# First stage of a hybrid attention layer: 256 instead of 516 weight columns, with the angles on GpSimd and identity products on TensorE

## The edit

The first stage of TensorE multiplies only the 256 columns that all tokens need. The 260 own index columns have a buffer (oraw) of their own, are loaded in two pieces behind x slices 5 and 6, rounded by ScalarE and split by VectorE after the x slices, and multiplied in one go after the sums of squares. The sums have 64 columns instead of 128 and lie in other banks. The angles move from VectorE, after the slices, to GpSimd, between slices 4 and 7, with other instructions for the rounding and the absolute value. The gains are loaded from ScalarE's queue. TensorE does 7 products of the identity by a tile of ones before slice 0, and 6 and 3 more before slice 1; nothing reads their result. Three hunks with declarations and one added wait are left out here.

```diff
@@ -161,6 +161,8 @@
 TIE_STEPS = 6
 ROPE_CALLS = 4
+BUSY_PRODUCTS = (7, 6, 3)
+ROUNDING = 1.5 * 2.0 ** 23
 
...
@@ -279,6 +281,7 @@
         xraw = at("xraw", [P, NX, SEQ], F32, G)
         fraw = at("fraw", [P, NX, FIRSTW], F32, G + 16 * K)
+        oraw = at("oraw", [P, KT, FIRSTW - KEYW], F32, G + 16 * K + NX * FIRSTW * 4)
         ka = at("ka", [P, TA, WIDTH], F32, G)
...
@@ -383,7 +387,6 @@
         @block.sync
         def _(sp):
-            sp.dma_start(gains[:, :], cols).then_inc(s_cols, 16)
             for k in range(KT):
...
@@ -393,11 +396,14 @@
 
                     sp.dma_start(xraw[:, 0, 0:512], xt[:, 0, 0:512]).then_inc(s_x0, 16)
-                sp.dma_start(fraw[:, k % NX, :], wfirst[:, k, :]).then_inc(s_wf[k % NX], 16)
+                sp.dma_start(fraw[:, k % NX, 0:KEYW], wfirst[:, k, 0:KEYW]).then_inc(s_wf[k % NX], 16)
                 if k == 0:
                     sp.dma_start(xraw[:, 0, 512:SEQ], xt[:, 0, 512:SEQ]).then_inc(s_x[0], 16)
                 else:
                     sp.dma_start(xraw[:, k % NX, :], xt[:, k, :]).then_inc(s_x[k % NX], 16)
+                if k in (KT - 3, KT - 2):
+                    n = 4 * (k - KT + 3)
+                    sp.dma_start(oraw[:, n:n + 4, :], wfirst[:, n:n + 4, KEYW:FIRSTW]).then_inc(s_oin, 16)
                 if k == NX - 1:
...
@@ -517,10 +523,54 @@
 
 
+            n_steps = [0]
+
+            def step(ins):
+                n_steps[0] += 1
+                ins.then_inc(s_pst, 1)
+                pool.wait_ge(s_pst, n_steps[0])
+
+            flat_a = [P, T + 2, HALF]
+
+            def read_positions():
+                pool.wait_ge(s_pos, 80)
+                pool.wait_ge(s_const, HALF)
+                step(g.tensor_copy(post[:, 0:T + 1], posr[:, :]))
+                for half, first in ((V_HALF, 0), (K_HALF, 1)):
+                    step(g.tensor_copy(post[half, 0:4].rearrange("p (e h) -> p e h", e=2), posn[half, :, first:4:2]))
+                step(g.tensor_copy(post[:, T + 1:T + 2], posn[:, 0, 1:2]))
+                step(g.tensor_tensor(ang[:, :, :], post[:, :].unsqueeze(2).to_broadcast(flat_a),
+                                     freq[:, :].unsqueeze(1).to_broadcast(flat_a), ALU.mult))
+
+            def whole_turns():
+                step(g.tensor_scalar(turns[:, :, :], ang[:, :, :], 1.0 / (2 * math.pi), ROUNDING, ALU.mult, ALU.add))
+                step(g.tensor_scalar(turns[:, :, :], turns[:, :, :], ROUNDING, None, ALU.subtract))
+
+                c1 = 6.28125
+                c2 = float(np.float32(np.round((2 * math.pi - c1) * 2 ** 20) / 2 ** 20))
+                c3 = 2 * math.pi - c1 - c2
+                for part in (c1, c2, c3):
+                    step(g.tensor_scalar(ang2[:, :, :], turns[:, :, :], part, None, ALU.mult))
+                    step(g.tensor_tensor(ang[:, :, :], ang[:, :, :], ang2[:, :, :], ALU.subtract))
+
+            def both_angles():
+                top = float(np.float32(3.1415925))
+                step(g.tensor_scalar(ang[:, :, :], ang[:, :, :], top, -top, ALU.min, ALU.max))
+                step(g.tensor_scalar(ang2[:, :, :], ang[:, :, :], 0.0, None, ALU.max))
+                step(g.tensor_scalar(turns[:, :, :], ang[:, :, :], 0.0, None, ALU.min))
+                step(g.tensor_tensor(ang2[:, :, :], ang2[:, :, :], turns[:, :, :], ALU.subtract))
+                g.tensor_scalar(ang2[:, :, :], ang2[:, :, :], -1.0, math.pi / 2, ALU.mult, ALU.add).then_inc(s_ang, 1)
+
             for k in range(KT):
                 pool.wait_ge(s_fhi, k + 1)
-                g.tensor_tensor(flo[:, k, :], fraw[:, k % NX, :], fhi[:, k, :].bitcast(F32), ALU.subtract)\
-                    .then_inc(s_flo, 1)
+                g.tensor_tensor(flo[:, k, 0:KEYW], fraw[:, k % NX, 0:KEYW], fhi[:, k, 0:KEYW].bitcast(F32),
+                                ALU.subtract).then_inc(s_flo, 1)
+                if k == 4:
+                    read_positions()
+                elif k == 5:
+                    whole_turns()
+                elif k == 6:
+                    both_angles()
 
...
@@ -621,6 +672,7 @@
 
 
+            a.dma_start(gains[:, :], cols).then_inc(s_cols, 16)
             act.wait_ge(s_const, HALF)
...
@@ -628,7 +680,7 @@
                 def first_high():
                     act.wait_ge(s_wf[k % NX], 16 * (k // NX + 1))
-                    a.activation(fhi[:, k, :], fraw[:, k % NX, :], ACT.Copy).then_inc(s_fhi, 1)
+                    a.activation(fhi[:, k, 0:KEYW], fraw[:, k % NX, 0:KEYW], ACT.Copy).then_inc(s_fhi, 1)
 
...
@@ -645,6 +697,11 @@
                         act.wait_ge(s_acc, 2 * (k - 1) + c + 1)
                     a.activation(psum[:, 6 + c, :], xraw[:, k % NX, c * 512:(c + 1) * 512], ACT.Square).then_inc(s_sq, 1)
+            for n in range(KT // 2):
+                if n == 0:
+                    act.wait_ge(s_oin, 32)
+                ks = slice(2 * n, 2 * n + 2)
+                a.activation(fhi[:, ks, KEYW:FIRSTW], oraw[:, ks, :], ACT.Copy).then_inc(s_ohi, 1)
             highs(C_K)
...
@@ -913,7 +970,19 @@
                 return psum[:, t // 2, t % 2 * KEYW:(t % 2 + 1) * KEYW]
 
+            def busy(count):
+                for _ in range(count):
+                    te.matmul(psum[:, B_SUMS, 0:P], ident[:, :], ones[:, :], start=True, stop=True)
+
+            pe.wait_ge(s_const, HALF + 7)
+            busy(BUSY_PRODUCTS[0])
+
             for k in range(KT):
+                if k == 1:
+                    pe.wait_ge(s_fhi, 2)
+                    busy(BUSY_PRODUCTS[1])
+                    pe.wait_ge(s_xhi, 3)
+                    busy(BUSY_PRODUCTS[2])
                 if k == 0:
...
@@ -941,26 +1010,26 @@
                         three(first_cols(t), *tokens(t)(k), fhi[:, k, 0:KEYW], flo[:, k, 0:KEYW], False, k == KT - 1,
                               skip_group_check=True)
-                ins = three(psum[:, B_OWN_I, 0:FIRSTW - KEYW], *own(k), fhi[:, k, KEYW:FIRSTW], flo[:, k, KEYW:FIRSTW],
-                            k == 0, k == KT - 1)
-            ins.then_inc(s_proj, 1)
-
             pe.wait_ge(s_const, HALF + 7)
             pe.wait_ge(s_acc, 2 * KT)
             for t in range(T):
                 slots = slice(t % 2 * 2 * P + t // 2, (t % 2 + 1) * 2 * P, 2) if t < 4 else slice(t * P, (t + 1) * P)
-                te.matmul(psum[:, B_SUMS + t // 4, t % 4 * P:(t % 4 + 1) * P], xacc[:, slots], ones[:, :],
-                          start=True, stop=True)
-            te.matmul(psum[V_HALF, B_OWN_I, 512 - P - HALFT:512 - P], xacc[:, P:2 * P:2], ones[:, 0:HALFT],
-                      start=True, stop=True)
-            te.matmul(psum[:, B_OWN_I, 512 - P:512], xacc[:, OWN_SLOTS], ones[:, :], start=True, stop=True)\
+                te.matmul(psum[:, B_SUMS, t * HD:(t + 1) * HD], xacc[:, slots], ones[:, 0:HD], start=True, stop=True)
+            te.matmul(psum[V_HALF, B_SUMS + 1, HD:2 * HD], xacc[:, P:2 * P:2], ones[:, 0:HD], start=True, stop=True)
+            te.matmul(psum[:, B_SUMS + 1, 0:HD], xacc[:, OWN_SLOTS], ones[:, 0:HD], start=True, stop=True)\
                 .then_inc(s_sums, 1)
+            for k in range(KT):
+                if k % 2 == 0:
+                    pe.wait_ge(s_olo, k // 2 + 1)
+                ins = three(psum[:, B_OWN_I, 0:FIRSTW - KEYW], *own(k), fhi[:, k, KEYW:FIRSTW], flo[:, k, KEYW:FIRSTW],
+                            k == 0, k == KT - 1)
+            ins.then_inc(s_proj, 1)
 
             def unit(kind, t, between=None):
                 n = UNIT_AT[kind, t]
                 c = UNIT_CHUNK[kind]
                 if n == 2:
-                    pe.wait_ge(s_ms, 1)
+                    pe.wait_ge(s_ms, 4)
                 if n >= 3:
...
@@ -1264,31 +1333,11 @@
                 part_low(name, (dl[:, 1, :], b[:, 0:256], dh[:, 1, :]), (dl[:, 0, :], b[:, 256:512], dh[:, 0, :]))
 
-            def angles():
-                flat = [P, T + 2, HALF]
-                dve.wait_ge(s_pos, 80)
-                dve.wait_ge(s_const, HALF)
-                step(v.tensor_copy(post[:, 0:T + 1], posr[:, :]))
-                for half, first in ((V_HALF, 0), (K_HALF, 1)):
-                    step(v.tensor_copy(post[half, 0:4].rearrange("p (e h) -> p e h", e=2), posn[half, :, first:4:2]))
-                step(v.tensor_copy(post[:, T + 1:T + 2], posn[:, 0, 1:2]))
-                step(v.tensor_tensor(ang[:, :, :], post[:, :].unsqueeze(2).to_broadcast(flat),
-                                     freq[:, :].unsqueeze(1).to_broadcast(flat), ALU.mult))
-                step(v.tensor_scalar(turns[:, :, :], ang[:, :, :], 1.0 / (2 * math.pi), None, ALU.mult))
-                step(v.tensor_copy(turni[:, :, :], turns[:, :, :]))
-                step(v.tensor_copy(turns[:, :, :], turni[:, :, :]))
-
-                c1 = 6.28125
-                c2 = float(np.float32(np.round((2 * math.pi - c1) * 2 ** 20) / 2 ** 20))
-                c3 = 2 * math.pi - c1 - c2
-                for part in (c1, c2, c3):
```

(25 more changed lines are left out.)

## What the kernel has to compute

```python
u = rmsnorm(h, norm_in_gain[layer])                    # x is (1, 1024, 1024)
proj = u @ w_in[layer]
qa, ka, va, za, qb, ckv, zb, iq, ik, iw = split_columns(proj)   # 512 x5, 128, 512, 256, 64, 4 columns
qa, ka = apply_rope(qa, ...), apply_rope(ka, ...)
y_a = rmsnorm(dilated_mixture(qa, ka, va) * silu(za), branch_norm_gain_a[layer])
ckv = rmsnorm(ckv, kv_norm_gain[layer])
kb = apply_rope(ckv @ w_uk[layer], cos, sin)
iq = apply_rope(iq, ...)                               # index queries, 4 heads of 64
ik = apply_rope(rmsnorm(ik, idx_k_norm_gain[layer]), cos, sin)
# index_score = sum_h iw * relu(iq . ik); the 256 best causal keys of each query
o_lat = indexed_sparse_attention(qb, kb, ckv, iq, ik, iw)
y_b = rmsnorm((o_lat @ w_uv) * silu(zb), branch_norm_gain_b[layer])
h = h + concatenate([y_a, y_b]) @ w_out[layer]
return rmsnorm(h, final_norm_gain)
```

## Baseline

| | |
|---|---|
| time, 3 runs | 210.63 us median (210.09 to 211.07) |
| profiled execution | 210.96 us, span of its slowest core 209.1 us (cores 207.4 to 209.1) |
| busy share of the span | PE 92%, PEld 80%, DVE 79%, ACT 67%, POOL 55% |
| granted TensorE clock, by core | 0.989 to 0.993 |
| chain that ended last, by engine | PE 57%, DVE 30%, issue 4%, DMA 3%, ACT 3% |
| 16 to 32 us: busy in 16 us | PE 16.00, DVE 16.00, ACT 16.00, DMA share 0.94 to 1.02 |

### Its profile

How to read it: one execution, slowest core, us unless ns; L and a number is a source line. 1 busy time by engine, 2 the same in 40 slices (tenths; PEclk the granted TensorE clock), 3 DMA queues, 4 the chain that set the end, 5 groups by cost and what they waited for, 6 DMA issues and landing times.

```text
span 209.1 us, 3382 instructions; the slowest of 8 cores (207.4 to 209.1 us)
## 1 busy us (share of the span) xinstructions
PE 191.7 (92%) x1112; PEld 167.9 (80%) x1112; DVE 165.3 (79%) x389; ACT 140.9 (67%) x297; POOL 115.0 (55%) x129
## 2 busy tenths in 40 slices
PE   0399999999999999999989899999999999999960
PEld 0299999999888998888858578889998997888740
DVE  0279999985659999999999999988977796748252
ACT  2589999176689569516918246789976889853231
POOL 2224531257945997999969965643951303951011
PEclk9999999999999999999999999999999999999997
DMA  5999997370642545694574740000472110620002
GB/s 96 218 338 256 254 277 250 84 219 4 187 118 95 141 118 157 167 196 157 159 209 131 190 119 2 0 3 0 129 213 63 51 49 3 113 89 0 3 2 100
DMA packets 14146, 25.93 MB, mean 124 GB/s; under 512 B 2608, under 2 KB 4016, under 8 KB 14128
## 3 DMA queue, kind: packets, MB, share of 16 engines
q1 hardware_dynamic: 14128, 25.71, 45.3%
HBM read 25.18 MB, written 0.52 MB: 123 GB/s over the span
## 4 chain that ended last, share of the span: by engine, by line
PE 57%; DVE 30%; issue 4%; DMA 3%; ACT 3%; SPq 1%; POOLq 0%; POOL 0%; DVEq 0%
DVE hits L1408 17%; PE psum L898 11%; PE psum L900 11%; PE psum L899 11%; PE psum L893 9%; PE psum L1116 5%; DVE cand L1442 4%; DMA xraw<-xt 3%; DVE acc L1441 3%; DVE mag L1438 3%; PE psum L1095 2%; PE psum L1096 2%; PE psum L1183 1%; PE psum L952 1%; PE psum L930 1%
## 5 line engine op out<-in xcount | busy, mean ns | idle before, releaser
L472 POOL TENSOR_TENSOR wlo<-wraw,whi 128x512 fp32r<-128x512 f32 x56 | 74.2, 1352 | 33.8 <-ACT whi L598 32.1
L898 PE MATMUL psum<-whi,uhi 128*128 128x512 f32 (+1 forms) x112 | 44.3, 395 | 1.1 <-POOL wlo L472 1.1
L899 PE MATMUL psum<-wlo,uhi 128*128 128x512 f32 (+1 forms) x112 | 42.9, 383 | 0.0
L900 PE MATMUL psum<-whi,ulo 128*128 128x512 f32 (+1 forms) x112 | 42.9, 383 | 0.0
L1408 DVE TENSOR_SCALAR_CACHE_REDUCE hits<-score,cand 128x1024 uint8<-128x1024 f32 x31 | 39.4, 1270 | 0.0
L598 ACT ACTIVATE whi<-wraw 128x512 fp32r<-128x512 f32 (+1 forms) x62 | 35.7, 621 | 0.4 <-DMA wraw<-wrest 0.4
L898 PEld LDWEIGHTS psum<-whi,uhi 128*128 128x128 f32 x112 | 21.0, 188 | 6.7 <-POOL wlo L472 3.5
L900 PEld LDWEIGHTS psum<-whi,ulo 128*128 128x128 f32 x112 | 21.0, 188 | 3.7
L899 PEld LDWEIGHTS psum<-wlo,uhi 128*128 128x128 f32 x112 | 21.1, 188 | 3.1
L522 POOL TENSOR_TENSOR flo<-fraw,fhi 128x516 fp32r<-128x516 f32 x8 | 10.5, 1310 | 19.1 <-ACT fhi L631 19.1
L1243 DVE TENSOR_TENSOR plo<-psum,phi 128x512 fp32r<-128x512 f32 x16 | 10.8, 689 | 5.3 <-PE psum L900 3.0
(11 more groups left out here) (256 smaller groups left out, 482.8 us busy)
## 6 DMA issues: line engine op xcount, KB each, us to landing
wraw<-wrest SPq DMA_DIRECT2D x56, 256.0 KB, 3.8
xraw<-xt SPq DMA_DIRECT2D x7, 512.0 KB, 8.4
fraw<-wfirst SPq DMA_DIRECT2D x8, 258.0 KB, 5.9
wraw<-wkeys SPq DMA_DIRECT2D x6, 224.0 KB, 8.9
xraw<-xt SPq DMA_DIRECT2D x2, 256.0 KB, 5.7
caus<-caus SPq DMA_DIRECT2D x1, 512.0 KB, 6.5
h<-xrows SPq DMA_DIRECT2D x1, 512.0 KB, 5.5
fgain<-fgain SPq DMA_DIRECT2D x1, 512.0 KB, 6.7
```

The costliest lines, as they stand in the source:

```text
L472: g.tensor_tensor(split_of(c, 1)[:, k, 0:CHUNK_W[c]], raw, hi, ALU.subtract).then_inc(s_wlo, 1)
L898: te.matmul(dst, xh, wh, start=first, stop=False, **kw)
L899: te.matmul(dst, xh, wl, start=False, stop=False, **kw)
L900: return te.matmul(dst, xl, wh, start=False, stop=last, **kw)
```

## On the chip

Slower: a run takes 0.68% more time than it did.

The changed kernel is slower: 211.94 us median of 5 runs (211.74 to 212.20), against 210.63 us before. The ratio is 1.0068, with a 95% interval of 1.0048 to 1.0087: slower by 0.7%, or 1.0 to 1.8 us. Ratios are of fast runs alone, without those in which the cores of one die ran at a lower granted clock or which ended over 1.5% above the fastest (one of five of the kernel before took 228.84 us). The forecast was 208.1 us, at least 206.3 and at most 209.7.

The account below looks back on a forecast made before the run. TensorE was taken to bound the first stage, VectorE close behind. Terms -1.7 - 2.5 + 2.9 - 1.2 gave -2.5 us at the start of unit K 1, hence 208.1 us, range 206.3 to 209.7 us.

Parts of the forecast that it names:

- Own columns taken from the slices, 2.5 us back: TensorE, slices 1 to 7: without own columns each slice costs 2.86 us instead of 3.21 us, giving back 2.5 us.
- unlikely case: Before slice 1, identity products cost 4.1 us while own loads delay x slices 6 and 7: 211.8 us; chance slower 0.04.
- The sums, 1.2 us back: Sums after the slices, 2.5 us from 37.58 to 40.10 us, should cost about half, 1.2 us less.
- Slice 1 earlier by 1.7 us: Identity products end the 0.21 us pace within slice 0; slice 1 begins at about 13.4 us instead of 15.1 us.
- Own products back, 2.9 us: The own columns return on TensorE after the slices as 24 products, adding 2.9 us.
- That all passes to the end: The 2.5 us gain at unit K 1's start passes over TensorE's index scores and threshold search to the end.

Follow-up runs that it names:

- both moves: The changed kernel with own weights loaded behind x slice 7 and angles reduced after slice 7's low weights: 209.97 us median, ratio 0.9953 to the kernel before.

## Review

### Why the prediction was wrong

The forecast was a gain of 2.5 us; the measured change is a loss of 1.3 us, ratio 1.0068 (1.0048 to 1.0087).

**The main cause.** The change takes the 260 own index columns out of the eight slices and multiplies them in one go behind the sums, 24 products, 2.97 us on the path that sets the end. In exchange the slices had to get shorter, and they hardly did: from the start of slice 1 to the sums it was 22.31 us before and 22.03 us after (medians over the cores), though TensorE's own work there fell to 20.0 us. TensorE ran into two waits that it didn't have before, one for GpSimd, which now computed the angles between its low parts of the weights, and one for the last slice of x, behind 1.04 MB of own weights in the queue. Each was in part hidden behind the other. With 21 of the 24 own products left out, the kernel's ratio to before fell from 1.0068 to 0.9954. With the two waits taken away (angles reduced after slice 7, own weights loaded last) and the own products kept, it fell to 0.9953 (0.9927 to 0.9978), and the 20.0 us appeared.

**Own columns taken from the slices, 2.5 us back.** This step failed. 24 products at 0.119 us a slice was right as work (with both waits gone the stretch is 2.3 us shorter than before), and VectorE and ScalarE did pass a slice in 2.8 us. What failed is that the forecast took these three engines for all that feeds the stage. It put the move of the angles to GpSimd at nothing, and it named the late loads only in its unlikely case:

- GpSimd. The angles took 3.45 us on VectorE, from 34.46 to 37.91 us, ahead of sums that ended only at 39.86 us. Between the low weights of slices 5 and 6 on GpSimd, eight of these small steps take 4.4 us (23.37 to 27.79 us), more than the 2.8 us of a slice, and every core waited before slice 6, by 0.3 to 1.6 us. With the reduction of the angles put behind slice 7, no core waited for GpSimd. The 128x80 TENSOR_TENSOR was mostly 0.36 us there (up to 0.67 us) against 0.24 us on VectorE, the TENSOR_SCALAR to whole turns 0.59 us with its added constant against 0.20 us without it, and on VectorE one fused step did what two do on GpSimd. The Trainium skill, "GPSIMD Engine Reference", section "Elementwise — side-by-side cycle accounting", measures a two-input elementwise operation of 2048 columns as 1.96 times slower there; at 80 columns the trace has 1.5 for most of that form, and 2.8 at worst.
- The loads. The weights of a slice shrank, but the own weights of 1.04 MB were put ahead of x slices 6 and 7 in the same queue. Slice 7, issued at 19.43 us, landed at 30.9 us on the slowest core; before, issued at 21.67 us, it landed 8.4 us later, at 30.1 us. With the own weights behind it instead, x slices 6 and 7 took 5.0 and 5.8 us, and TensorE waited for x on no core. But for the 8 KB of gains, the bytes ahead of slice 7 were the same before and after the change, and with the DMA share at 0.90 to 1.03 in every 3 us from 8 us to 32 us on that core its arrival could hardly move forward, whatever TensorE did. The Trainium skill, "DMA: Bandwidth & Descriptors", section "Queues, rings and completion order", says that on each DMA engine the descriptors are consumed in ring order; the landing times agree.

The loads were named in the forecast's sentence on how it could end slower, which put 211.8 us on them together with slow identity products. The time was close to that, in part by luck. That sentence priced nine identity products at 0.46 us each, 4.1 us on the path; they took 0.22 us each, 1.95 us in all, and with them left out the start of unit K 1 (the first projection unit behind the own products) didn't move. And GpSimd wasn't named.

**The sums, 1.2 us back.** This term failed too. Halving their columns from 128 to 64 moved the whole group from 2.45 us (37.41 to 39.86 us) to 2.40 us (35.51 to 37.91 us). From 128 down to 64, the moving columns don't set the pace of these float32 products; the weight loads, 128x128 in both, were left as they were. The Trainium skill, "TensorE: Matmul & The Clock Gate", section "Back-to-back issue gap", says that in a stream of weight loads and matmuls both set the spacing. No run changed the weight loads here, so that part is argued and not shown.

**Slice 1 earlier by 1.7 us.** The size was right: 13.88 us before, 12.12 us after, at the median. The reason given was half right. The identity products should end the slow pace of 0.21 us a product within slice 0, and on six of eight cores they did: the products with the low weights ran at 0.12 us there, while with the identity products left out all eight cores ran them at 0.21 us. But slice 1 didn't start earlier for it: without the identity products it started at 11.88 us. On four of those six cores it started 0.15 us after the low part of x slice 1 was ready, so its own x held it. On the two cores that stayed slow, the slowest two of the profiled execution, the nine products in the gap delayed it by 1.2 and 1.6 us. What all cores have is an earlier slice 0, at 5.47 us instead of 8.13 us (medians): before, ScalarE had to wait until 7.47 us for the weights of slice 0, 258 KB, and in the changed kernel, with 128 KB, it began to round them at 4.93 us. No run separates the smaller loads from the new queue of the gains.

**Own products back, 2.9 us.** Right: 2.97 us.

**That all passes to the end.** Right from K 1 on: after its start a core needs 169.1 to 169.9 us in both kernels. It was not right ahead of it: every core of the changed kernel waits before slice 6 or 7, so an earlier slice 1 isn't passed on as such. Sum of the medians: -1.76 - 0.28 - 0.05 + 2.97 = +0.88 us, against a K 1 that starts 0.84 us later, and 1.02 us later on the slowest core. That is one execution of each kernel, and the measured loss is 1.0 to 1.8 us.

With both waits gone the gain is 1.0 us (0.5 to 1.5 us) of the 2.5 us forecast. What is missing then is about what the sums didn't give back (1.15 us) and the slices' 2.3 us for 2.5 us.

### What to carry to other kernels

When the engine that bounds a stage gets less work, list all that feeds the stage, with its period and its last arrival, and take the slowest: here GpSimd with 4.4 us of small steps inside a 2.8 us slice, and a load whose bytes ahead of it hadn't changed. Work that is moved out of a loop into a series behind it costs in full at once, while the loop gives it back only as far as the next feeder allows. Two feeders that are late together hide one another, so a test that frees one of them and shows little says nothing against it; free both. And read more than the slowest core: on core 0 alone the identity products seem to do nothing for the pace, on six others they do.

### What the runs showed of the hardware

- The slow pace of TensorE at the start (0.21 us for a 256-column product, against 0.12 us later) isn't visible in the granted clock, which reads 1.00, the 2.4 GHz level, in every 3 us stretch from 2 to 17 us on core 0, before and after:

```profile
5.00:8.00 3.00, 2.51 (x12) 2.22 (x12) 1.61 (x4) 2.13 (x6) 1.09 (x1) 1.00 0.92 177
8.00:11.00 3.00, 3.00 (x16) 3.00 (x16) 1.22 (x3) 0.69 (x3) 0.73 (x1) 1.00 0.95 256
```

  These are two stretches of the changed kernel: busy time of PE, PEld, DVE, ACT and POOL, then the granted clock, the DMA share and GB/s. PE is busy for all of the second one, at the slow pace, under a clock that reads 1.00. With seven identity products from 2.46 us on, the products with the low weights of slice 0 were at the fast pace on six of eight cores, without any on none. Why two cores stayed slow is open.
- The same 0.21 us came back once under a clock that does show it. With both moves, on core 5, TensorE was idle for 1.84 us before 12.60 us, took up work again, and was at 0.21 us a product from 14.0 to 17.2 us, where the granted clock reads 0.50, the 1.2 GHz level:

```profile
11.00:14.00 3.00, 1.40 (x10) 1.30 (x11) 1.38 (x3) 2.21 (x5) 0.00 (x0) 1.00 1.04 314
14.00:17.00 3.00, 3.00 (x16) 3.00 (x15) 2.95 (x7) 3.00 (x7) 0.74 (x1) 0.50 0.74 181
```

- A lower mean clock on a single core goes with a longer span. In the 39 runs of the kernel before that the ratios of the experiments use, no core had a mean granted clock below 0.987. Without the identity products 7 of 80 core spans had 0.983 to 0.985; they took 210.1 us at the mean against 208.7 us for the others. Part of that kernel's time can be this; what brings it on was not tested.
- x slice 7, of 512 KB, issued at 19.43 us and 19.69 us, took 11.5 us with 1.04 MB of own weights ahead of it in the queue and 5.8 us with them behind it.
- VectorE's 512-column low part is 1.12 us when GpSimd works on 516 columns beside it and 0.75 us when GpSimd's part has 256 columns and comes earlier. In slice 5 of the changed kernel, where GpSimd does angles at the same time, it is 0.95 us. No run changed this alone.
